# Who normalises the heads of an attention unit: two and two, or one and three

## The chip, the cores and the metric

The kernel runs on the 8 cores of one Trainium2 chip. All cores run the same program on their own tokens, with no exchange between them. The metric is the device time of the slowest core in microseconds (us). A core has five engines that run their own instruction lists side by side and wait for each other by semaphores: TensorE (PE) multiplies matrices and turns tiles, VectorE (DVE) and ScalarE (ACT) do elementwise work, GpSimd (POOL) helps with elementwise work on data in the on-chip memory SBUF, and SyncE (SP) starts transfers. TensorE writes to the eight banks of a second on-chip memory, PSUM.

## The reference, cut to what matters

One encoder layer with two parallel mixers on 4096 tokens of width 1024:

```
h = rms_norm(x, norm_g);  proj = h @ w_in
q, k, v, z_a, u_b, z_b, g_a, g_b = split(proj)
# per block of 128 queries: keys of the block before, the block itself and the block after
scores = q . k / 8 - slope_h * |t - s|          (masked outside a window of 128)
m = max(max(scores), sink);  p = exp(scores - m)
denom = sum(p) + exp(sink - m)
attn = (p @ v) / denom * silu(z_a)
pool = group means of u_b (windows 2, 4, 8, 16) - u_b, mapped, scaled, * silu(z_b)
x = x + (sigmoid(g_a) * (attn @ w_a) + sigmoid(g_b) * (pool @ w_b)) @ w_out
out = rms_norm(x, final_norm_g)
```

There are 8 query heads and 2 key/value heads. The division by `denom` is the place that this case is about.

## The kernel before, in words

Each core owns 512 tokens (4 blocks of 128) and a halo of one block on both sides. Tensors lie with features on the partitions and tokens along the free dimension. All products are made in a split form: every operand is a high part `hi` (rounded) and a low part `lo = value - hi`, and three matmuls hi*hi + hi*lo + lo*hi go into one PSUM bank (lines 1044 to 1046). The weights come as 52 tiles, one after the other (`TILES`). A tile is loaded by SyncE, its high part is written by ScalarE (line 491) and its low part by VectorE (line 717).

The program has three long stretches. First comes the input: norm, keys, values, queries and `za`. Then come nine steps (`STEPS`), of which the first eight each hold one attention unit. A unit is one block of 128 queries with one key/value head, so four query heads, numbered j = 0 to 3; units count from 0 to 7 (`UNITS` = 8). Each step also has a dense tile of the pooling branch (`u`, `zb`), so that TensorE has matmuls to do while the other engines do the softmax. Last come the gates, the branch projections (`ab`) and the output projection.

The order on each engine is written out by hand. In step s, and with n = s for the unit that starts and n = s-1 for the one that is finished:

- TensorE computes the scores of unit s (lines 1137 and 1139), two banks in turn, with parts of the dense tile between them. Heads 0 and 1 come first. Head 2 uses the bank of head 0 again, so it waits until VectorE has read that bank (`max_done`). Then come the transposes of unit s-1 (`turn_p`, line 1152), which wait for `norm_dve` and `norm_act`, more dense matmuls, and the products with the values of unit s-1 (`values`, lines 1164 and 1165), which wait for `pt_lo_done`.
- VectorE reads the scores bank, adds the bias and takes the maximum, head by head (`maxima`, line 865). Then it writes the low parts of the transposed probabilities of unit s-1 (`probs_lo`, line 892), a weight tile's low part (line 717), in some steps `gate_mixed` (line 924), and then `normalise` of unit s: it adds the sink's term to the row sums (line 879), takes the reciprocal (line 882) and multiplies the probabilities of heads 0 and 1 by it (line 886). After that come `output_sum` of unit s-1 (line 899, which waits for `low_read` from ScalarE), and at the start of the next step the read of a dense bank (line 815) and the next unit's maxima.
- ScalarE copies the transposed probabilities of unit s-1 (`probs_hi`, line 605), makes the exponentials of unit s (line 593), copies the lower half of the value product (`take_low`, line 615), and multiplies heads 2 and 3 by the reciprocal (`normalise`, line 624). Then come `pooled_his` (line 640) in even steps, and at the start of the next step `pool_out_hi` (line 644) and the tanh of the gate (line 581) where there is a `zb` tile, the high parts of weight tiles (line 491), and the next `probs_hi`.
- GpSimd makes the window sums of the pooling branch in odd steps (line 423), and some products and low parts (lines 435, 440, 446, 451).

The probabilities `p` lie in SBUF as float32, 128 partitions by 384 keys for each head; the trace calls their buffer `arena_f`.

Of the kernel before, what the change touches and what calls it, by code (L numbers as in the profile page):

```python
# [20 lines left out]
ALU = mybir.AluOpType  # L21
# [8 lines left out]
G = 4  # L30
# [53 lines left out]
def build(nc, x, x_t, w_in_t, w_ab_t, w_out_t, pool_w, attn_sink, pool_scale, norm_g_t, final_g,  # L84
          edge_mask, edge_counts, out):
    with ExitStack() as ctx:
        def sb(name, shape, dt=F32):
            return ctx.enter_context(nc.sbuf_tensor(name, shape, dt))

        def sem(name):  # L90
            return ctx.enter_context(nc.semaphore(name))
# [31 lines left out]
        row_sum = sb("row_sum", [P, 2, G])  # L123
# [14 lines left out]
        p = arena_f[:, 0:2 * G * 3 * P].rearrange("p (b h k) -> p b h k", b=2, h=G)  # L138
# [86 lines left out]
        norm_dve = sem("norm_dve")  # L225
# [256 lines left out]
        def _(act):  # L482
# [136 lines left out]
            def normalise(n):  # L619

                act.wait_ge(den_done, 2 * n + 2)
                for j in range(2, G):
                    pj = p[:, n % 2, j, :]
                    ins = nc.scalar.activation(pj, pj, ACT.Copy, scale=row_sum[:, n % 2, j:j + 1])
                ins.then_inc(norm_act, 1)
# [47 lines left out]
            for s in range(len(STEPS)):  # L673
                finish(STEPS[s - 1] if s else HEAD_TILES[-1:])
                if s:
                    probs_hi(s - 1)
                if s >= 3 and s % 2 == 1:
                    attention_hi((s - 3) // 2)
                if s < UNITS:
                    exps(s)  # L680
                if s:
                    take_low(s - 1)
                if s < UNITS:
                    normalise(s)
                if s >= 2 and s % 2 == 0:
                    pooled_his(s // 2 - 1)
# [23 lines left out]
        def _(dve):  # L710
# [166 lines left out]
            def normalise(n):  # L877
                dve.wait_ge(exp_done, n + 1)
                nc.vector.tensor_tensor(row_sum[:, n % 2, :], row_sum[:, n % 2, :],
                                        sink_term[:, n % 2, :], ALU.add).then_inc(den_done, 1)  # L880
                dve.wait_ge(den_done, 2 * n + 1)
                nc.vector.reciprocal(row_sum[:, n % 2, :], row_sum[:, n % 2, :]).then_inc(den_done, 1)
                dve.wait_ge(den_done, 2 * n + 2)
                for j in range(2):
                    pj = p[:, n % 2, j, :]
                    ins = nc.vector.tensor_scalar(pj, pj, row_sum[:, n % 2, j:j + 1], None, ALU.mult)
                ins.then_inc(norm_dve, 1)

            def probs_lo(n):
                for kt in range(3):  # L890
# [100 lines left out]
            for s, tiles in enumerate(STEPS):  # L991
                last = STEPS[s - 1][-1] if s else None
                if s and last[0] == "zb":
                    read_dense(last)
                if s == UNITS:
                    finish(STEPS[s - 1])
                if s < UNITS:
                    maxima(s)
                if s and last[0] == "u":
                    read_dense(("u_end", last[1]))  # L1000
                if s:
                    probs_lo(s - 1)
                if s == 0:
                    silu(HEAD_TILES[-1])
                    split(INDEX[HEAD_TILES[-1]] + SPLITS)
                    read_dense(tiles[-1])
                elif s < UNITS:
                    finish(STEPS[s - 1])
                if tiles[0][0] == "mix":
                    gate_mixed(tiles[0][1])  # L1010
                if s < UNITS:
                    normalise(s)
                if s and tiles[-1][0] == "u":
                    read_dense(tiles[-1])
                if s == UNITS:
                    output_sum(s - 1)
                if s >= 2 and s % 2 == 0:
                    pooled(s // 2 - 1)
                if 0 < s < UNITS:
                    output_sum(s - 1)  # L1020
# [303 lines left out]
```

## Time and profile before

Three runs took 349.99 us in the median (349.9 to 350.64). The profiled execution took 349.74 us.

| | value |
|---|---|
| profiled execution, device time | 349.74 us |
| its span on the slowest core (core 1) | 348.0 us |
| spans of all cores | 346.5 to 348.0 us |
| mean granted TensorE clock, all cores | 0.988 to 0.997 of full |
| VectorE busy | 217.3 us (62%) |
| ScalarE busy | 155.4 us (45%) |
| GpSimd busy | 65.2 us (19%) |

All times that follow count from the first instruction of core 1. The steps with attention units lie between about 78 and 167 us. The busy shares are means over the whole span: between 118 and 128 us VectorE is busy for 9.30 of 10 us, and over the span for 62%. Matmuls are pipelined, so a matmul's row shows a duration that reaches into the next one; the distance between the starts of two rows (their pitch) says more than a duration. The same holds in a smaller measure for VectorE and ScalarE.

### The profile page before, as it was taken

Reading aid. Unit: us, or ns where it says so; the run is one execution under the profiler, and the core shown is the slowest. Engines: PE = TensorE matmul, PEld = TensorE weight load, DVE = VectorE, ACT = ScalarE, POOL = GpSimd, SP = SyncE. Lnnn points to the kernel's source line nnn. Section 1 sums busy time; section 2 is a strip of 40 time slices with the busy share of each in tenths; the row PEclk is TensorE's granted clock in tenths of the full one; section 3 lists DMA queues with packets and bytes.
Section 4 is the critical chain, followed back from the end, with each engine's and each line's share of the span. In section 5 each row is a group of like instructions: output and inputs, shape, how many; then the busy total and the mean of one; then the engine's idle time right before and its main releaser. Section 6 shows DMA issues by size and latency. Waiting matters only on the chain.

```text
span 348.0 us, 4197 instructions; the slowest of 8 cores (346.5 to 348.0 us)
## 1 busy us (share of the span) xinstructions
PE 333.6 (96%) x1596; PEld 275.6 (79%) x1596; DVE 217.3 (62%) x347; ACT 155.4 (45%) x274; POOL 65.2 (19%) x58
## 2 busy tenths in 40 slices
PE   6999999999999999999999999999999999999991
PEld 3787787889898897988688888888888888888881
DVE  2698699758798989989655435353535353512166
ACT  3593456436668767776352322313132332312142
POOL 1070890000205438066420000000000000000031
PEclk9999999999999999999999999999999999999998
DMA  7971313222001121102374551313232332230015
GB/s 192 273 264 62 121 63 95 93 85 99 8 8 54 62 69 61 66 5 70 113 205 164 175 181 60 122 61 121 69 115 81 101 114 77 110 123 0 0 51 192
DMA packets 12213, 34.67 MB, mean 100 GB/s; under 512 B 2336, under 2 KB 2848, under 8 KB 12192
## 3 DMA queue, kind: packets, MB, share of 16 engines
q1 hardware_dynamic: 12048, 34.39, 30.7%
q8 instruction: 13, 0.21, 0.2%
q14 instruction: 8, 0.07, 0.1%
q10 hardware_dynamic: 144, 0.00, 0.0%
HBM read 32.29 MB, written 2.10 MB: 99 GB/s over the span
## 4 chain that ended last, share of the span: by engine, by line
PE 74%; DVE 14%; DMA 3%; ACT 3%; issue 3%; SPq 1%; POOL 1%; POOLq 0%; DVEq 0%
PE bank L1044 22%; PE bank L1046 22%; PE bank L1045 22%; DMA arena_f<-in_x_t 3%; DVE w_lo L717 3%; PE bank L1152 3%; DVE h_lo L723 2%; PE bank L1137 2%; DVE k_lo L821 1%; PE bank L1139 1%; PE bank L1164 1%; PE bank L1165 1%; DVE u L752 1%; ACT h_hi L496 1%; DVE arena_f L815 1%
## 5 line engine op out<-in xcount | busy, mean ns | idle before, releaser
L1044 PE MATMUL bank<-h_hi,w_hi 128*128 128x512 f32 (+1 forms) x288 | 107.8, 374 | 1.2 <-DVE w_lo L717 1.2
L1046 PE MATMUL bank<-h_hi,w_lo 128*128 128x512 f32 (+1 forms) x288 | 106.7, 370 | 0.0
L1045 PE MATMUL bank<-h_lo,w_hi 128*128 128x512 f32 (+1 forms) x288 | 106.7, 370 | 0.0
L717 DVE TENSOR_TENSOR w_lo<-raw,w_hi 128x1024 fp32r<-128x1024 f32 (+1 forms) x52 | 63.0, 1218 | 52.6 <-ACT w_hi L491 52.6
L1044 PEld LDWEIGHTS bank<-h_hi,w_hi 128*128 128x128 f32 x288 | 54.3, 188 | 11.1 <-DVE w_lo L717 1.9
L1046 PEld LDWEIGHTS bank<-h_hi,w_lo 128*128 128x128 f32 x288 | 54.3, 189 | 9.9
L1045 PEld LDWEIGHTS bank<-h_lo,w_hi 128*128 128x128 f32 x288 | 54.3, 189 | 9.3
L491 ACT ACTIVATE w_hi<-raw 128x1024 fp32r<-128x1024 f32 (+1 forms) x52 | 51.0, 989 | 20.1 <-PE bank L1046 20.1
L473 POOL TENSOR_TENSOR y_rstd<-y_ms,minus_half 128x1 f32<-128x1 f32 x4 | 2.6, 661 | 162.3 <-DVE y_ms L953 162.2
L587 ACT ACTIVATE arena_f<-arena_f 128x512 f32<-128x512 f32 x16 | 10.1, 632 | 45.5 <-DVE arena_f L815 45.5
L815 DVE TENSOR_TENSOR arena_f<-bank,rstd_row 128x512 f32<-128x512 f32 x26 | 17.8, 685 | 18.6 <-PE bank L1046 18.6
L1046 PE MATMUL bank<-w_hi,arena_r 128*128 128x512 f32 x64 | 25.3, 395 | 0.0
L1045 PE MATMUL bank<-w_lo,arena_r 128*128 128x512 f32 x64 | 25.2, 394 | 0.0
L1044 PE MATMUL bank<-w_hi,arena_r 128*128 128x512 f32 x64 | 25.2, 394 | 0.0
L629 ACT ACTIVATE arena_r<-arena_f 128x512 fp32r<-128x512 f32 x8 | 5.1, 632 | 42.5 <-DVE arena_f L937 42.5
L865 DVE CUSTOM_DVE_ANT_0 arena_f<-bank,bias 128x384 f32<-128x384 f32 x32 | 17.1, 553 | 6.6 <-PE bank L1139 6.2
L934 DVE SCALAR_TENSOR_TENSOR arena_f<-arena_f,bank 128x512 f32<-128x512 f32 x16 | 10.3, 683 | 16.1 <-PE bank L1046 16.1
L593 ACT ACTIVATE arena_f<-arena_f,minus_max 128x384 f32<-128x384 f32 x32 | 19.3, 618 | 1.7 <-DVE minus_max L870 1.7
L605 ACT ACTIVATE arena_r<-bank 128x512 fp32r<-128x512 f32 x24 | 12.6, 599 | 9.1 <-PE bank L1152 9.1
L723 DVE SCALAR_TENSOR_TENSOR h_lo<-arena_f,g_col,h_hi 128x768 fp32r<-128x768 f32 x8 | 12.1, 1535 | 6.3 <-ACT h_hi L496 6.3
L892 DVE TENSOR_TENSOR arena_r<-bank,arena_r 128x512 fp32r<-128x512 f32 x24 | 15.0, 679 | 0.3
L1046 PEld LDWEIGHTS bank<-w_hi,arena_r 128*128 128x128 f32 x64 | 12.1, 188 | 2.8
(143 smaller groups left out, 523.7 us busy)
## 6 DMA issues: line engine op xcount, KB each, us to landing
raw<-in_w_in SPq DMA_DIRECT2D x32, 512.0 KB, 3.3
raw<-in_w_ab SPq DMA_DIRECT2D x8, 512.0 KB, 3.6
raw<-in_w_out SPq DMA_DIRECT2D x8, 512.0 KB, 3.3
arena_f<-in_x_t SPq DMA_DIRECT2D x8, 384.0 KB, 11.0
arena_f<-in_x SPq DMA_DIRECT2D x4, 512.0 KB, 5.2
out<-arena_f SPq DMA_DIRECT2D x8, 256.0 KB, 2.1
raw<-in_w_in SPq DMA_DIRECT2D x4, 256.0 KB, 7.0
g_final<-in_final_g SPq DMA_DIRECT2D x1, 512.0 KB, 12.6
```

Of the source, the lines that this page charges most:

```text
L491: nc.scalar.activation(w_hi[:, w % SPLITS, 0:n], raw[:, w % RAWS, 0:n], ACT.Copy).then_inc(split_hi, 1)
L593: nc.scalar.activation(pj, pj, ACT.Exp, bias=minus_max[:, n % 2, j:j + 1], accum_out=row_sum[:, n % 2, j:j + 1])
L605: nc.scalar.activation(pt_hi[kt], t_bank[kt][:, :], ACT.Copy).then_inc(pt_hi_done, 1)
L717: nc.vector.tensor_tensor(w_lo[:, w % SPLITS, 0:n], raw[:, w % RAWS, 0:n], w_hi[:, w % SPLITS, 0:n].bitcast(F32), ALU.subtract).then_inc(s ...
L723: nc.vector.scalar_tensor_tensor(h_lo[:, k, :], xt[:, k, :], g_col[:, k:k + 1], h_hi[:, k, :].bitcast(F32), ALU.mult, ALU.subtract).then_i ...
L815: nc.vector.tensor_tensor(dst, src, rstd, ALU.mult).then_inc(dense_read, 1)
L865: nc.vector.tensor_tensor_reduce(p[:, n % 2, j, :], bank[j % 2][:, 0:3 * P], bias[:, kv * G + j, :], 1.0, -3.0e38, ALU.add, ALU.max, row_m ...
L892: nc.vector.tensor_tensor(pt_lo[kt], t_bank[kt][:, :], pt_hi[kt].bitcast(F32), ALU.subtract).then_inc(pt_lo_done, 1)
L1044: nc.tensor.matmul(dst, a[0], b[0], start=start, stop=False)
L1045: nc.tensor.matmul(dst, a[0], b[1], start=False, stop=False)
L1046: return nc.tensor.matmul(dst, a[1], b[0], start=False, stop=stop)
L1152: ins = nc.tensor.transpose(t_bank[kt][:, j * P:(j + 1) * P], p[:, n % 2, j, kt * P:(kt + 1) * P], ident[:, :])
```

## The change

In `normalise` the probabilities of head 1 are multiplied by ScalarE and not by VectorE. VectorE's semaphore `norm_dve` now comes from its single instruction (head 0), and `norm_act` from ScalarE's third.

```
@@ ScalarE, normalise(n)
                 act.wait_ge(den_done, 2 * n + 2)
-                for j in range(2, G):
+                for j in range(1, G):
                     pj = p[:, n % 2, j, :]
                     ins = nc.scalar.activation(pj, pj, ACT.Copy, scale=row_sum[:, n % 2, j:j + 1])
                 ins.then_inc(norm_act, 1)
@@ VectorE, normalise(n)
                 dve.wait_ge(den_done, 2 * n + 2)
-                for j in range(2):
-                    pj = p[:, n % 2, j, :]
-                    ins = nc.vector.tensor_scalar(pj, pj, row_sum[:, n % 2, j:j + 1], None, ALU.mult)
-                ins.then_inc(norm_dve, 1)
+                nc.vector.tensor_scalar(p[:, n % 2, 0, :], p[:, n % 2, 0, :], row_sum[:, n % 2, 0:1], None,
+                                        ALU.mult).then_inc(norm_dve, 1)
```

VectorE's order at the end of step 3 (unit 3) and the start of step 4, before: the gate of the pooling branch, the row sums, the two products, `output_sum` of unit 2, the read of a `zb` bank, and the first maximum of unit 4.

```order
L924 SCALAR_TENSOR_TENSOR arena_f<-bank,half_scale,arena_f 128x512
L879 TENSOR_TENSOR row_sum<-row_sum,sink_term 128x4
L882 RECIPROCAL row_sum<-row_sum 128x4
L886 TENSOR_SCALAR arena_f<-arena_f,row_sum 128x384 x2
L899 SCALAR_TENSOR_TENSOR prod<-bank,prod 64x512
L815 TENSOR_TENSOR arena_f<-bank,rstd_row 128x512
L865 ISA arena_f,row_max<-bank,bias 128x384
```

The same place after the change (the lines behind the change are two lower in number):

```order
L922 SCALAR_TENSOR_TENSOR arena_f<-bank,half_scale,arena_f 128x512
L879 TENSOR_TENSOR row_sum<-row_sum,sink_term 128x4
L882 RECIPROCAL row_sum<-row_sum 128x4
L884 TENSOR_SCALAR arena_f<-arena_f,row_sum 128x384
L897 SCALAR_TENSOR_TENSOR prod<-bank,prod 64x512
L815 TENSOR_TENSOR arena_f<-bank,rstd_row 128x512
L865 ISA arena_f,row_max<-bank,bias 128x384
```

One `TENSOR_SCALAR` is gone, and nothing changes its place. The other seven units are the same in this.

ScalarE's order at the same place, as a difference; `po_hi` is the pooling branch's output, and `scratch` takes the tanh of a gate.

```order
 L596 ACTIVATE sink_term<-sink_term 128x4
 L615 ACTIVATE prod<-bank 64x512
-L624 ACTIVATE arena_f<-arena_f,row_sum 128x384 x2
+L624 ACTIVATE arena_f<-arena_f,row_sum 128x384 x3
 L644 ACTIVATE po_hi<-arena_f 128x512
 L581 ACTIVATE scratch<-arena_f 128x512
```

One `ACTIVATE` of 128 by 384 is added behind the copy of line 615 and ahead of all that the next step needs from ScalarE. The instructions of TensorE, GpSimd and SyncE and their order stay as they are.

## Rows read from the trace of the kernel before

**Rows 1.** The page, busy time of TensorE, its share of the span, instructions.
```profile
PE 333.6 (96%) x1596; PEld 275.6 (79%) x1596; DVE 217.3 (62%) x347; ACT 155.4 (45%) x274; POOL 65.2 (19%) x58
```

**Rows 2.** The waits: who waited for whom, us in total, times, the longest.
```profile
PE bank L1137 <- DVE row_max L865: 1.4, 2, 1.1
...
ACT arena_r L605 <- PE bank L1152: 9.1, 7, 2.8
```

**Rows 3.** The timeline of TensorE: start, duration, instruction [idle before, who ended it].
```profile
117.23 0.29 PE L1045 MATMUL bank<-h_lo,w_hi 128*128 128x264 f32 x1
117.36 0.28 PE L1046 MATMUL bank<-h_hi,w_lo 128*128 128x264 f32 x1
...
117.87 0.44 PE L1137 MATMUL bank<-arena_r,qa 128*128 128x384 f32 x1 [0.24 <-DVE row_max L865]
...
138.25 0.28 PE L1046 MATMUL bank<-h_hi,w_lo 128*128 128x264 f32 x1
...
139.66 0.44 PE L1137 MATMUL bank<-arena_r,qa 128*128 128x384 f32 x1 [1.13 <-DVE row_max L865]
```

**Rows 4.** The timeline of VectorE, unit 3 and step 4.
```profile
114.75 1.07 DVE L886 TENSOR_SCALAR arena_f<-arena_f,row_sum 128x384 f32<-128x384 f32 x1
115.74 0.41 DVE L886 TENSOR_SCALAR arena_f<-arena_f,row_sum 128x384 f32<-128x384 f32 x1
116.07 0.68 DVE L899 SCALAR_TENSOR_TENSOR prod<-bank,prod 64x512 f32<-64x512 f32 x1
```

**Rows 5.** The timeline of VectorE, unit 5 and step 6.
```profile
135.74 1.08 DVE L886 TENSOR_SCALAR arena_f<-arena_f,row_sum 128x384 f32<-128x384 f32 x1
...
136.74 1.20 DVE L886 TENSOR_SCALAR arena_f<-arena_f,row_sum 128x384 f32<-128x384 f32 x1
137.86 0.67 DVE L899 SCALAR_TENSOR_TENSOR prod<-bank,prod 64x512 f32<-64x512 f32 x1
```

**Rows 6.** The timeline of GpSimd, the window sums beside these.
```profile
114.56 1.04 POOL L423 TENSOR_TENSOR sums<-sums 128x512 f32<-128x512 f32 x1
...
135.55 1.05 POOL L423 TENSOR_TENSOR sums<-sums 128x516 f32<-128x516 f32 x1
...
136.68 1.04 POOL L423 TENSOR_TENSOR sums<-sums 128x512 f32<-128x512 f32 x1
```

**Rows 7.** All instructions of one line: duration ns least/median/most, first and last start.
```profile
L886 DVE TENSOR_SCALAR arena_f<-arena_f,row_sum x16: 407/420/1210, 85.2 to 158.5; 128x384 f32<-128x384 f32 x16
...
L624 ACT ACTIVATE arena_f<-arena_f,row_sum x16: 600/604/619, 85.2 to 158.5; 128x384 f32<-128x384 f32 x16
```

**Rows 8.** The timeline of ScalarE, units 3, 5 and 7.
```profile
114.78 0.59 ACT L615 ACTIVATE prod<-bank 64x512 f32<-64x512 f32 x1 [1.18 <-PE bank L1165]
...
117.38 0.63 ACT L581 ACTIVATE scratch<-arena_f 128x512 f32<-128x512 f32 x1 [0.47 <-DVE arena_f L815]
...
119.68 1.57 ACT L605 ACTIVATE arena_r<-bank 128x512 fp32r<-128x512 f32 x3 [0.53 <-PE bank L1152]
...
135.67 0.59 ACT L615 ACTIVATE prod<-bank 64x512 f32<-64x512 f32 x1 [1.18 <-PE bank L1165]
...
157.95 1.11 ACT L624 ACTIVATE arena_f<-arena_f,row_sum 128x384 f32<-128x384 f32 x2
...
160.89 0.63 ACT L581 ACTIVATE scratch<-arena_f 128x512 f32<-128x512 f32 x1 [1.31 <-DVE arena_f L815]
```

**Rows 9.** The timeline of TensorE in step 8, the last step.
```profile
160.75 0.49 PE L1152 MATMUL bank<-ident,arena_f 128*128 128x128 f32 x3
...
165.80 0.50 PE L1164 MATMUL bank<-arena_r 128*128 128x512 f32 x1
166.14 0.39 PE L1165 MATMUL bank<-arena_r 128*128 128x512 f32 x1
```

**Rows 10.** The timeline of GpSimd, the window sums of unit 7's step.
```profile
158.40 2.42 POOL L423 TENSOR_TENSOR sums<-sums 128x520 f32<-128x520 f32 x2
```

**Rows 11.** The timeline of VectorE, `output_sum` beside them.
```profile
159.59 0.67 DVE L899 SCALAR_TENSOR_TENSOR prod<-bank,prod 64x512 f32<-64x512 f32 x1
```

## The prediction

> **What bounds the kernel now.** I read the page first. TensorE is busy for 333.6 us of its span, 96%, the others for 19 to 79% [rows 1]. The reader is to see that TensorE sets the time, and that another engine's work can bring a gain only where TensorE waits for it. So the waits come next, those of TensorE alone. In the steps with attention units only one line of it waits long enough to be listed: the scores (line 1137) wait for VectorE's maxima, 1.4 us in two waits, the longest 1.1 us [rows 2]. It does not wait for the normalised probabilities. The change can therefore not pay by making those ready sooner. It can pay by what stands behind them on VectorE.
>
> The timeline of TensorE shows where the two waits lie: at 117.87 us (step 4) and at 139.66 us (step 6) [rows 3]. Both are head 2 of a unit, which wants the bank that head 0's maximum must first have read. The loss is larger than the idle time listed. Matmuls of 264 columns start 0.13 us apart (117.23, 117.36). From 117.36 to the next start it is 0.51 us, so 0.38 us are lost; from 138.25 to 139.66 it is 1.41 us, so 1.28 us are lost [rows 3].
>
> Then I followed VectorE back from each wait. In step 4, `output_sum` (line 899) starts at 116.07, and the scores' matmul 1.80 us later [rows 3, 4]. In step 6 it starts at 137.86, and the matmul again 1.80 us later [rows 3, 5]. In these 1.80 us VectorE reads a `zb` bank and takes head 0's maximum without a pause, so an earlier start of line 899 is an earlier matmul by as much. What stands right in front of line 899 is the pair of products of line 886, one of which the change takes away.
>
> **The change part by part.** VectorE loses 8 of 16 products of 128 by 384. Their median is 420 ns and their longest 1210 ns [rows 7]. What one is worth is the distance between its start and the start of what follows. In unit 3 the first product runs 1.07 us from 114.75, and the second 0.41 us from 115.74, followed 0.33 us later by line 899 [rows 4]. In unit 5 both are long: 1.08 us from 135.74 and 1.20 us from 136.74, with line 899 after 1.12 us [rows 5]. The reason is in GpSimd's rows. A window sum runs from 114.56 to 115.60, one from 135.55 to 136.60 and one from 136.68 to 137.72 [rows 6]. Each long product starts inside one of them and ends 0.2 us after it ends: the product waits until GpSimd's instruction is over. The short one starts when GpSimd has nothing running. So one product taken away is worth 0.33 us in unit 3 (it is the second, unblocked place that goes) and 1.12 us in unit 5 (the second blocked place goes).
>
> After the change line 899 can start at 115.74 and at 136.74. It also waits for ScalarE's copy of line 615, which ends at 115.37 (114.78 + 0.59) and at 136.26 (135.67 + 0.59) [rows 8]. Both are early enough, by 0.37 and 0.48 us; these margins are what is late next. So the matmuls come 0.33 and 1.12 us earlier. TensorE could take 0.38 and 1.28, so both shifts are used in full and some 0.05 and 0.16 us of waiting are left.
>
> A third term is small. In step 8 a matmul with the values takes 0.50 us beside 0.39 us of the next one, a stop of 0.11 us inside [rows 9]. It waits for the low parts of the probabilities. These wait for ScalarE's copies, and ScalarE stood idle for 1.31 us before the tanh of line 581, until VectorE had read the last `zb` bank at 160.89 [rows 8]. That read stands behind unit 7's products too. With one of them gone the read is about 1.1 us earlier (the spacing of unit 5, as GpSimd runs window sums there as well, [rows 10]). I take all 0.11 us.
>
> ScalarE gains 8 copies of 384 columns. One takes 600 to 619 ns alone [rows 7], but two take 1.11 us, so another adds 0.51 us (1.11 - 0.60) [rows 7, 8]. That is 4.1 us of work in eight units, and I cost it at nothing, for three reasons. First, `turn_p` waits for it: in unit 7 the copies end at 159.06 (157.95 + 1.11), and the transposes start at 160.75, so 1.69 us of cover against 0.51 us [rows 8, 9]. Second, behind it come the tanh and the weight splits before the next `probs_hi`. In unit 3, the tightest, ScalarE stands idle 0.47 us before line 581 and 0.53 us before line 605, 1.00 us together [rows 8]. TensorE's own 0.33 us come off, which leaves 0.67 us against 0.51 us. Third, in unit 7 the cover is the 1.31 us before line 581, of which the earlier read takes up to 1.1 us, but then line 581 starts when the copies are done, still about 0.8 us earlier than now. If the cover of a unit were gone, that unit would pay up to 0.51 us.
>
> In the other units (0, 1, 2, 4, 6) TensorE lists no wait for VectorE, and VectorE waits for TensorE's scores; a product less gives it more idle time and TensorE nothing.
>
> The sum is 0.33 + 1.12 + 0.11 = 1.56 us. Its upper end is the whole loss, 0.38 + 1.28 + 0.11 = 1.77 us. Its lower end is 0.33 us, if the blocked place is not recovered (below). I take 1.56, since the spacings are read at the very places. The profiled execution took 349.74 us; 348.18 is left. The median of the runs shown is 0.25 us higher, so I forecast 348.4 us.
>
> By the Trainium skill the move goes the wrong way. Its page "Perfetto Trace Analysis" (Optimizing Scalar/DVE Operations) says that an operation with a DVE performance mode is faster there, and that moving work to Scalar may make sense only if DVE is saturated. "VectorE: DVE Perf Modes" (The TRN2 errata) prices it: an estimate from its table for 384 columns at double rate is 0.26 us for DVE and 0.51 us for ScalarE. This trace agrees with the second price (0.51) and shows 0.33 us for the first where GpSimd is idle [rows 4], but 1.12 us beside a window sum [rows 5]. By the page's price each stop would give back 0.26 us, and the kernel would take about 349.5 us.
>
> **The rivals.**
>
> A: The block passes on. GpSimd's second sum runs until 137.72, and line 899 starts then whatever stood before it. Then only step 4 pays, 0.33 us, and the time is 349.99 - 0.33 = 349.7 us. For it speaks that every product beside a sum was held. Against it, line 899 took 0.67 us at 159.59 while GpSimd ran two sums from 158.40 to 160.82, the same as 0.68 in unit 3 with GpSimd idle [rows 4, 10, 11].
>
> B: A product is worth only its unblocked spacing, 0.33 us, in both steps. This would be so if the product left in unit 5 were held until the later of the two sums: GpSimd could take its turn first. The gain is 0.66 us and the time 349.3 us. The first product of the pair did get its turn between the sums now (it ended at 136.82, [rows 5, 6]), which speaks against it.
>
> C: Nothing is gained. The 1.56 us come back as another wait, such as a weight tile or ScalarE's copies, since TensorE arrives earlier everywhere. The time is 350.0 us. No row has a wait of this size just behind step 6, but a part of it could return.
>
> D, slower: ScalarE becomes the bound at line 605. It decides when the added copy exceeds a unit's idle time there, 1.00 us in unit 3 and 1.31 us in unit 7 [rows 8], plus what the values have in hand. If every unit paid its 0.51 us, it would be 4.1 us against 1.56 us gained, so 349.99 + 2.5 = 352.5 us; four units paying it would already be 0.5 us slower, 350.5. Before line 605 ScalarE now waits for TensorE in 7 of 8 units, 9.1 us in all [rows 2], which is more than twice the 4.1 us added, so this is unlikely.
>
> **How the numbers follow.** I give my forecast 0.70, A 0.08, B 0.07, C 0.08 and D 0.07. A difference below 0.2%, 0.7 us, is about what a measurement of this kernel cannot tell from none. Faster by more than that holds my forecast and about half of B: 0.74. Within it are A, C and the other half of B: 0.19. Slower is 0.07. The forecast's own range is 347.9 to 348.9 us. The full range goes to 347.8 below (the upper sum, 1.77, less a little for a different run) and to 349.9 above, so that it takes in A and B and leaves out D and most of C.
>
> **What would show it.** In the profile after: the product beside the window sum in unit 5 should still take about 1.1 us, and line 897 (899 before) should follow after 1.0 us at about 136.4 (0.33 earlier from step 4). The wait of line 1137 for the maxima should fall from 1.4 us to less than 0.2 us. ScalarE's three copies should take 1.6 us, with the idle time before line 605 down by about 0.5 us in each unit but not gone. VectorE should be less busy by about 4.2 us: the products that go are the second ones, six at 0.33 us of spacing and those of units 5 and 7 at 1.12. The forecast is wrong if line 897 starts no earlier against the scores, if TensorE lists a wait on `turn_p` or the values, or if the wait for a weight tile grows by what step 6 gives back.

## The result and the profile after

The changed kernel takes 348.66 us in the median of 5 runs, the kernel before 350.1 us in 5 runs on the same chip. The ratio is 0.9946 with a 95% interval of 0.9933 to 0.996, so the gain is 1.4 to 2.3 us. The forecast for the median was 348.4 us. The profiled execution took 348.46 us, before 349.74 us; for it 348.18 was worked out. In some executions (two of these five) a core pair has a granted clock of about 0.91 and not 0.99 and the time is 363 us or more; all ratios here leave these out, all losses are read on cores with the usual clock, and of the kernel with units 0, 1, 2, 4 and 6 there is no other execution, so it has no ratio.

| | before | after |
|---|---|---|
| profiled execution | 349.74 us | 348.46 us |
| span of the slowest core | 348.0 us (core 1) | 346.7 us (core 0) |
| VectorE busy | 217.3 us | 213.9 us |
| ScalarE busy | 155.4 us | 159.1 us |
| scores wait for the maxima | 1.4 us, 2 times | not listed |
| TensorE's loss between 70 and 180 us | 3.50 us | 1.93 us |

The last row is worked out from TensorE's timeline on core 0 (the attention steps and the first gate tiles), and it is the measure that the experiments below use. Each distance from one start to the next is taken, less the usual distance for that shape (0.234 us for 512 columns, 0.123 for 264, 0.175 for 384, 0.109 for 128), and what is over 0.04 us is summed. It is the same to about 0.05 us from core to core in all runs but one (named below), while whole runs scatter by 0.3 us and more. The difference is 1.57 us.

The page's first part after the change, busy us (share of the span) x instructions:

```profile
PE 334.1 (96%) x1596; PEld 275.3 (79%) x1596; DVE 213.9 (62%) x339; ACT 159.1 (46%) x282; POOL 65.9 (19%) x58
```

TensorE is as busy as before [rows 1]; ScalarE has 8 instructions more, VectorE 8 fewer. The waits of TensorE after the change, who waited for whom, us in total, times, longest:

```profile
PE bank L1205 <- POOL ident L354: 1.6, 1, 1.6
PE bank L1042 <- DVE w_lo L717: 1.2, 2, 0.7
PE bank L1075 <- ACT h_hi L496: 1.0, 2, 0.6
PE bank L1112 <- DVE u L779: 0.8, 1, 0.8
```

The line of the scores (1137 before, 1135 now) is gone from it, where [rows 2] had 1.4 us. The timeline of TensorE at the two places (start, duration, instruction):

```profile
116.81 0.28 PE L1044 MATMUL bank<-h_hi,w_lo 128*128 128x264 f32 x1
117.00 0.44 PE L1135 MATMUL bank<-arena_r,qa 128*128 128x384 f32 x1
...
137.37 0.28 PE L1044 MATMUL bank<-h_hi,w_lo 128*128 128x264 f32 x1
137.66 0.44 PE L1135 MATMUL bank<-arena_r,qa 128*128 128x384 f32 x1
```

The distances are 0.19 and 0.29 us, where they were 0.51 and 1.41 [rows 3]. So 0.06 and 0.16 us are left of losses of 0.38 and 1.28. In step 8 the stop of 0.11 us among the matmuls with the values [rows 9] is gone too; the two at its place now start 0.23 us apart:

```profile
163.78 0.39 PE L1162 MATMUL bank<-arena_r 128*128 128x512 f32 x1
164.01 0.39 PE L1163 MATMUL bank<-arena_r 128*128 128x512 f32 x1
```

VectorE in steps 4 and 6:

```profile
114.21 1.07 DVE L884 TENSOR_SCALAR arena_f<-arena_f,row_sum 128x384 f32<-128x384 f32 x1
115.20 0.68 DVE L897 SCALAR_TENSOR_TENSOR prod<-bank,prod 64x512 f32<-64x512 f32 x1
...
134.87 1.08 DVE L884 TENSOR_SCALAR arena_f<-arena_f,row_sum 128x384 f32<-128x384 f32 x1
135.86 0.67 DVE L897 SCALAR_TENSOR_TENSOR prod<-bank,prod 64x512 f32<-64x512 f32 x1
```

Each product that stayed is still held by a window sum (1.07 and 1.08 us), and line 897 follows 0.99 us after its start in both. Before, the pair took 1.32 and 2.12 us until line 899 [rows 4, 5]. From line 897 to the scores' matmul it is 1.80 us (115.20 to 117.00, 135.86 to 137.66), as it was before. GpSimd beside unit 5, both sums in one row and then the second by itself:

```profile
134.68 2.17 POOL L423 TENSOR_TENSOR sums<-sums 128x516 f32<-128x516 f32 x2
137.51 1.30 POOL L451 TENSOR_TENSOR po_lo<-arena_f,po_hi 128x512 fp32r<-128x512 f32 x1 [0.66 <-ACT po_hi L644]
```
```profile
135.81 1.05 POOL L423 TENSOR_TENSOR sums<-sums 128x512 f32<-128x512 f32 x1
```

The two window sums run until 136.85. Line 897 starts 0.05 us after the second has started, ends inside it and takes its usual 0.67 us: it is not held.

### The profile page after: what moved, and what is told of

Its sections match the earlier page's. It is cut to its first block, busy times and chain, and to the rows that moved or that the text cites. A ratio compares the mean times of both kernels' runs of the same rounds, so it can differ in the third digit from the quotient of the medians.

```text
span 346.7 us, 4197 instructions; the slowest of 8 cores (344.4 to 346.7 us)
## 1 busy us (share of the span) xinstructions
PE 334.1 (96%) x1596; PEld 275.3 (79%) x1596; DVE 213.9 (62%) x339; ACT 159.1 (46%) x282; POOL 65.9 (19%) x58
## 4 chain that ended last, share of the span: by engine, by line
PE 78%; DVE 10%; DMA 3%; issue 3%; ACT 3%; SPq 1%; POOL 1%; POOLq 0%; DVEq 0%
PE bank L1042 23%; PE bank L1044 23%; PE bank L1043 23%; PE bank L1150 3%; DMA arena_f<-in_x_t 3%; DVE w_lo L717 2%; DVE h_lo L723 2%; PE bank L1135 2%; PE bank L1137 2%; PE bank L1163 2%; PE bank L1162 2%; DVE k_lo L821 1%; DVE u L752 1%; ACT h_hi L496 1%; POOL x_rstd L374 1%
## 5 line engine op out<-in xcount | busy, mean ns | idle before, releaser
L717 DVE TENSOR_TENSOR w_lo<-raw,w_hi 128x1024 fp32r<-128x1024 f32 (+1 forms) x52 | 63.9, 1235 | 53.0 <-ACT w_hi L491 52.9
```

Source lines behind the costliest of these rows:

```text
L717: nc.vector.tensor_tensor(w_lo[:, w % SPLITS, 0:n], raw[:, w % RAWS, 0:n], w_hi[:, w % SPLITS, 0:n].bitcast(F32), ALU.subtract).then_inc(s ...
```

## The experiments

**Which units pay?** Head 1 goes to ScalarE only in three units:

```
-                for j in range(2, G):            # ScalarE
+                for j in range(1 if n in (3, 5, 7) else 2, G):
-                for j in range(2):               # VectorE
+                for j in range(1 if n in (3, 5, 7) else 2):
```

> Head 1 goes to ScalarE in units 3, 5 and 7 alone; the other units stay as before. My theory (the gain is made only where a VectorE product stands beside a window sum and TensorE waits behind it) expects the whole gain: the listed wait of the scores for the maxima (1.4 us before) gone, the losses of 0.38 and 1.28 us down to below 0.1 and 0.2, and the time 1.4 to 1.6 us below before. The rival (every one of the eight products gives its share, 1.4 us over 8) expects three eighths of it, about 0.5 us. A rival by which ScalarE's load in the other units costs something expects this kernel to be faster than the full change.

The ratio to before is 0.9949 (0.9927 to 0.9972), and the loss 1.93 us, exactly that of the full change. Three units make the whole gain. The next kernel is the complement, with the condition `n not in (3, 5, 7)`.

> Head 1 goes to ScalarE in units 0, 1, 2, 4 and 6 alone, the complement of the run before. My theory expects no change, within 0.1 us of before, with the wait of the scores for the maxima again at 1.4 us in two places. The rival (every product counts) expects five eighths of the gain, 0.9 us. If ScalarE's added copies cost anything, this run is slower than before.

This kernel has no ratio; its profile settles it. Its waits and timeline of TensorE, core 0:

```profile
PE bank L1137 <- DVE row_max L865: 1.4, 2, 1.1
```
```profile
139.07 0.44 PE L1137 MATMUL bank<-arena_r,qa 128*128 128x384 f32 x1 [1.14 <-DVE row_max L865]
```

Both waits are back in full and the loss is 3.50 us, the same as before to the hundredth (3.48 to 3.52 on cores 0 to 5). Five products taken off VectorE are worth nothing. Nor do five copies more on ScalarE cost anything.

**Is it the window sums that make a product expensive?** Both kernels with the sums cut short, so that they leave out all but 8 columns of each window sum:

```
-                    nc.gpsimd.tensor_tensor(dst, src[:, 0:width], src[:, step:step + width],
+                    nc.gpsimd.tensor_tensor(dst[:, 0:8], src[:, 0:8], src[:, step:step + 8],
```

> The kernel before, with GpSimd's window sums cut to 8 columns each, so the sums of the pooling branch are left out for all other columns; every wait and instruction stays. My theory (the long products were held by the window sums) expects both products of each unit at about 0.42 us, the low part of the weight tile in unit 3 at 1.22 us and not 1.97, no listed wait of the scores, and the time 1.6 to 1.8 us below before with the pair still on VectorE. The rival (the load on VectorE is what matters, the block is incidental) expects a gain of at most half of that, and 1 us products that stay.

The ratio is 0.9941 (0.9917 to 0.9964), about 2 us faster than before with the pair still on VectorE, and the loss is 1.50 us. All instructions of line 886 on the slowest core (duration ns least/median/most), and the pair of unit 5 on VectorE's timeline:

```profile
L886 DVE TENSOR_SCALAR arena_f<-arena_f,row_sum x16: 411/418/423, 85.1 to 155.6; 128x384 f32<-128x384 f32 x16
```
```profile
134.96 0.75 DVE L886 TENSOR_SCALAR arena_f<-arena_f,row_sum 128x384 f32<-128x384 f32 x2
135.72 0.68 DVE L899 SCALAR_TENSOR_TENSOR prod<-bank,prod 64x512 f32<-64x512 f32 x1
```

The longest product takes 423 ns, where it was 1210 [rows 7]. TensorE's stops at the scores of steps 4 and 6 and at the values of step 8 are gone altogether. That is 2.00 us of loss, where I had expected 1.6 to 1.8, because a restart of 0.11 us behind each of the two waits went with them. One part of the expectation missed: `w_lo` in unit 3 stayed at 1.97 us. What held it was GpSimd's `attention_lo` (line 440, 109.55 to 110.84 there, `w_lo` from 109.96), which this edit leaves at its full width.

> The changed kernel with the same short window sums (left out but for 8 columns). My theory expects it within 0.2 us of the run before it, since without the block TensorE has nothing left to wait for in steps 4 and 6: the change is then worth nothing. The rival (a product less on VectorE pays for itself) expects it another 0.5 us or more below the kernel with short sums and the pair on VectorE.

The ratio is 0.9943 (0.9914 to 0.9972), and the loss 1.49 us against 1.50. Without the sums in the way the change is worth nothing. This settles the theory: a product less on VectorE pays only because the window sums make VectorE late, and not by VectorE's load. In step 6 the distance that goes is itself a wait for GpSimd (1.12 us). In step 4 it is an unheld product's 0.33 us, which pays since holds ahead of it (the first product took 1.07 us) had made VectorE late.

**How much more can ScalarE carry?** Copies added behind the three in every unit; for two:

```
+        spare = sb("spare", [P, 4, 3 * P])
                 ins.then_inc(norm_act, 1)
+                for i in range(2):
+                    nc.scalar.activation(spare[:, i, :], h_hi[:, 0, 0:3 * P].bitcast(F32), ACT.Copy,
+                                         scale=row_sum[:, n % 2, 3:4])
```

> The changed kernel with one more copy per unit, 0.51 us. Idle time before line 605 is 0.26 and 0.37 us in units 3 and 5 and 0.80 to 0.94 in units 1, 2, 4 and 6. My theory: in step 5 (unit 4's copies, 0.94 us idle) ScalarE is still in time, VectorE keeps its turn in front of the window sum, and the cost is below 0.3 us. If the cost is proportional to the copies (rival D), it is about half of what two cost, 0.9 us.

> The changed kernel with two more ScalarE copies of 128 by 384 in every unit, right behind the three (they read a constant part of h_hi and write a spare buffer that nobody reads). That is 1.02 us more per unit, where the changed kernel has 0.26 us (unit 3) to 0.94 us idle before line 605 in units 1 to 6. By my theory ScalarE's lateness is partly absorbed by what the values and the next unit have in hand, so this costs 0 to 0.5 us. Rival D (ScalarE is the bound as soon as its idle time before line 605 is used up) expects the overrun of each unit on the clock, about 2 us in sum.

> The same with four more copies, 2.04 us per unit. ScalarE is idle for about 3.9 us in two steps of the changed kernel (0.93, 1.18, 0.26 and 1.54 us), and 4.1 us are added, so here ScalarE must have become the bound of the steps: both theories expect it slower, by 2 to 6 us, with TensorE waiting at the values or the scores. If it is not, I have misread where ScalarE's cover lies.

| copies more per unit | ratio to before (interval) | TensorE's loss |
|---|---|---|
| 0 (the change) | 0.9946 (0.9933 to 0.996) | 1.93 us |
| 1 | 0.9961 (0.9947 to 0.9975) | 2.06 us |
| 2 | 1.0005 (0.9993 to 1.0018) | 3.68 us |
| 4 | 1.0103 (1.0085 to 1.0121) | 7.44 us (6.60 on cores 4 and 6) |

One copy costs 0.13 us, the second 1.62 us, so the cost is no rate for each copy. The 0.13 us are a stop of 0.10 us in step 8 that is back, and some hundredths. My expectation of at most 0.5 us for two was wrong, and D's figure of about 2 us met the time. But for about half of it the profile shows another mechanism than D's. TensorE waits with two copies more:

```profile
PE bank L1138 <- DVE row_max L868: 0.9, 1, 0.9
```

This is step 6 again, the very wait that the change removes. VectorE and GpSimd in step 5 with two copies more:

```profile
132.61 2.11 DVE L720 TENSOR_TENSOR w_lo<-raw,w_hi 128x1024 fp32r<-128x1024 f32 x1
```
```profile
132.59 1.05 POOL L424 TENSOR_TENSOR sums<-u 128x518 f32<-128x518 f32 x1
```

And in the changed kernel:

```profile
132.48 1.21 DVE L717 TENSOR_TENSOR w_lo<-raw,w_hi 128x1024 fp32r<-128x1024 f32 x1
```
```profile
132.48 2.12 POOL L423 TENSOR_TENSOR sums<-u 128x518 f32<-128x518 f32 x1
```

The two start together, and one of them waits for the other. In the changed kernel VectorE has its turn first (1.21 us) and GpSimd's sum takes 2.12 us. With two copies more it is the other way round: the sum takes 1.05 us and VectorE's `w_lo` 2.11, 0.9 us late. It was so on all eight cores: with two copies more GpSimd's sum starts 0.01 to 0.05 us ahead, in the changed kernel the two starts lie within 0.01 us. A shift of a few hundredths goes with 0.9 us.

To tell this from D, GpSimd's sum was made to wait for that `w_lo`:

```
                 pool.wait_ge(dense_read, dense_index(("u_end", g)))
+                if g == 2:
+                    pool.wait_ge(split_lo, split_count(INDEX[("u", g)] + SPLITS))
```

> The changed kernel with two more copies per unit, and one wait more: in step 5 GpSimd starts its window sums only when VectorE's low part of that step's weight tile is done. With two more copies alone, GpSimd's first window sum of step 5 started 0.02 us ahead of VectorE's w_lo (132.59, 132.61), which then took 2.11 us and not 1.21, and the wait of the scores was back at 0.94 us. My new theory: that lost turn, and not ScalarE as a bound, is the larger part of what two copies cost. It expects w_lo at 1.21 us again, the listed wait of 0.94 us gone, and the time 0.8 to 1.1 us below the run without the added wait (349.3 at most). Rival D (ScalarE's overrun itself) expects no more than 0.2 us of it back.

The ratio is 0.9993 (0.9977 to 1.0009) and the loss 3.09 us, so 0.59 us of 1.75 came back: less than I expected, more than D's 0.2. (The times alone would not tell: the interval overlaps that of two copies more.) VectorE and TensorE's waits of this kernel:

```profile
134.24 1.21 DVE L722 TENSOR_TENSOR w_lo<-raw,w_hi 128x1024 fp32r<-128x1024 f32 x1
...
136.03 0.62 DVE L884 TENSOR_TENSOR row_sum<-row_sum,sink_term 128x4 f32<-128x4 f32 x1
...
136.90 1.08 DVE L889 TENSOR_SCALAR arena_f<-arena_f,row_sum 128x384 f32<-128x384 f32 x1
```
```profile
PE bank L1140 <- DVE row_max L870: 0.3, 1, 0.3
```

`w_lo` is short again, and 0.32 us of the wait's 0.94 remain: the delayed sum (135.58 to 136.63) now holds the row sums of line 884 for 0.62 us instead of 0.34. So most of the 0.31 us by which step 6 still loses more than in the changed kernel is the same contest at another place (0.28 us).

An estimate for two copies more, step by step from TensorE's timeline, is then this. Step 6 loses 0.93 us more than in the changed kernel, of which 0.90 is the lost turn. Step 8 loses 0.5 us more (0.27 and 0.11 us of it are waits before and inside the products with the values, whose low parts VectorE writes late, behind ScalarE's copies), and two other score waits 0.1 to 0.2 us each. This second part, some 0.8 us, fits rival D, though no run isolates it. Both were at work. With four copies TensorE waits in five steps for the scores (2.6 us) and 1.1 us for the values. ScalarE then has an idle time before its copies of the transposed probabilities in one unit only (0.30 us), so there it is the bound.

**What is left behind the units.** The largest loss that remains in this stretch is the wait for the weight tile `ga 1` (0.59 us and a restart). Its split was moved ahead, in this form on both engines:

```
                 if s:
                     probs_hi(s - 1)              # VectorE: probs_lo(s - 1)
+                if s == UNITS:
+                    split(INDEX[("ga", 0)] + SPLITS)
...
-            finish(STEPS[-1])
+            gate_tanh(("ga", 0))                 # VectorE: read_dense(("ga", 0))
```

> The changed kernel with the split of the weight tile ga 1 (both halves) moved ahead in the last step: on ScalarE ahead of take_low of unit 7, where it stands idle for 3 us, and on VectorE ahead of output_sum, where it stands idle for 1.45 us. This is aimed at the largest wait that is left behind the units (0.42 us listed at line 1042, 0.59 us of loss and 0.11 us of restart). I expect 0.6 to 0.7 us less than the changed kernel, and that wait gone; the rival is that the matmuls of the pooling map before it, which wait for output_sum's followers, come later by as much, and nothing is gained.

The ratio is 0.9948 (0.993 to 0.9966), and the loss 1.66 us, so 0.27 us gained and not 0.65. The wait for `ga 1` is gone; in its place the `mix` matmul waits:

```profile
PE bank L1046 <- POOL arena_r L446: 0.3, 1, 0.3
```
```profile
163.93 1.23 DVE L719 TENSOR_TENSOR w_lo<-raw,w_hi 128x1024 fp32r<-128x1024 f32 x1 [0.60 <-ACT w_hi L491]
165.18 0.69 DVE L899 SCALAR_TENSOR_TENSOR prod<-bank,prod 64x512 f32<-64x512 f32 x1
```

`output_sum` could start at 164.76 (ScalarE's copy of line 615, 164.17 + 0.59) and starts at 165.18 behind `w_lo`; what the mix waits for follows from it. The rival was right for 0.4 us of it. The time shows no gain over the change (0.9946); only the loss does.

With head 0 of units 3, 5 and 7 on ScalarE as well (`range(0 if n in (3, 5, 7) else 1, G)`, no product on VectorE and no wait for one there):

> The changed kernel with head 0 too on ScalarE in units 3, 5 and 7, without the early split. Together with the early split it lost no time in steps 4 and 6 any more. I expect the same here: the 0.16 and 0.28 us of loss gone, 0.3 to 0.4 us less than the changed kernel, with the wait for the weight tile behind the units as it was (0.4 us).

A single execution stands for its time, 348.81 us, which says little beside an expected 0.35 us. The loss is 1.60 us, so 0.33 us less than the change, as expected: nothing is lost in steps 4 and 6, a stop of 0.10 us is back in step 8, and the wait for the tile is 0.40 us.

> The early split, and in units 3, 5 and 7 head 0 also on ScalarE, so that VectorE has no product there at all. Line 897 can then start as soon as line 615 is done, 0.36 us earlier in step 4 and 0.44 us in step 6, which is more than the 0.16 and 0.28 us still lost there (stop and restart). ScalarE's fourth copy takes 0.51 us of 0.26 and 0.37 us idle time before line 605; by my theory that overrun is absorbed. I expect 1.0 to 1.1 us less than the changed kernel. By rival D the overrun goes on the clock and this is no faster than the early split alone.

The ratio to before is 0.9926 (0.9905 to 0.9948), the lowest of all runs, from two executions (347.17 and 347.48 us), and its interval overlaps that of the change. The loss is 1.17 us, 0.76 less than the change and not 1.0: the mix still waits, as with the early split alone, and a stop of 0.11 us is back in step 8. D's account (no faster than the early split alone, 1.66 us) is wrong here.

> As the run with both (all on ScalarE in units 3, 5 and 7, and the early split), but only ScalarE's half of the split is moved ahead; VectorE's half stays behind output_sum and the pooling. With VectorE's half in front, output_sum started 0.4 us late, and the mix matmul waited 0.36 to 0.49 us for what follows it. I expect that loss to fall to about 0.1 us and the wait for the tile ga 1 to stay gone, so 0.2 to 0.3 us less than that run, about 1.3 us less than the changed kernel. The rival is that VectorE's half comes too late for ga 1 now, and the wait returns there.

This missed. The ratio is 0.9941 (0.9924 to 0.9959) and the loss 1.76 us, 0.6 us more than with both halves in front. The wait of TensorE, and VectorE and GpSimd ahead of it:

```profile
PE bank L1045 <- POOL arena_r L446: 0.8, 1, 0.8
```
```profile
166.32 1.21 DVE L719 TENSOR_TENSOR w_lo<-raw,w_hi 128x1024 fp32r<-128x1024 f32 x1
```
```profile
166.54 2.12 POOL L446 TENSOR_TENSOR arena_r<-sums,arena_r 128x512 fp32r<-128x512 f32 x1 [1.36 <-ACT arena_r L640]
```

`output_sum` did start early. But VectorE's half, which no longer waits for ScalarE, now starts 0.22 us ahead of GpSimd's `pooled_lo` (line 446) and holds it: 2.12 us, where it took 1.29 with both halves in front. The mix matmul waits for just that. The tile `ga 1` was in time, so the rival missed as well. It is the same contest as in step 5, lost this time by the one for whom TensorE waits.

## Why the prediction was right, point by point

- **Where TensorE waits, and what stands in front.** Right. The gain is made in units 3, 5 and 7 alone, shown by the two halves of the change.
- **Step 4, 0.33 us, and step 6, 1.12 us.** 0.32 us (0.38 - 0.06) and 1.12 us (1.28 - 0.16) are measured, and what is left agrees with the 0.05 and 0.16 us named. Line 897's new start by the product's spacing, 1.0 us, is 0.99 us.
- **Step 8, 0.11 us.** The stop [rows 9] is gone: all these matmuls start 0.22 to 0.24 us apart. But it was close. I had the `zb` read 1.1 us earlier, and counted on that. The low parts themselves came only 0.13 us earlier against the matmuls: 1.10 us ahead of the first one with the values (161.75, 162.85), before 0.97 us (163.88, 164.85). The weight splits in front of them took longer (the last point).
- **The sum.** 1.56 us stands against 1.57 in the loss. Its upper end of 1.77 us was too low: it left out the restarts of 0.11 us, and with short sums 2.00 us went.
- **The rivals.** A fell: line 897 ran its usual 0.67 us inside a window sum. B fell: step 6 gave 1.12 us and not 0.33. C fell: the stops behind the units (from 169 us on) sum to 0.85 us in both kernels. D fell for this change: the next point. By an estimate from the prices of the Trainium skill ("VectorE: DVE Perf Modes", The TRN2 errata), 0.26 us for a product, two stops would have given 0.5 us. This trace gave 1.12 us in one of them.
- **ScalarE's copies cost nothing.** Right in the result, since five of them alone left the loss at 3.50 us. The step behind it was partly wrong. I wrote that the idle time before line 605 falls by about 0.5 us in each unit. It fell by 0.50 in units 0, 2, 4 and 6, but by only 0.07, 0.27 and 0.15 in units 1, 3 and 5 (now 0.80, 0.26 and 0.37 us), 2.5 us in sum (9.1 to 6.6), because there ScalarE had idled in front of the tanh too. The second error is the price of an overrun, "up to 0.51 us" for a unit whose cover is gone. It counts ScalarE's own lateness alone. With two copies more a single step lost 0.93 us, although `w_lo` started only 0.04 us later against TensorE's matmuls: the rest is a lost turn against GpSimd.
- **VectorE's busy time.** Predicted 4.2 us less, measured 3.4. Line 717 takes 63.9 us where it took 63.0: in step 8 its two splits took 2.22 us and not 1.41, since they now start while GpSimd works on `po_lo` (158.80 to 160.54). It cost TensorE nothing, with about 0.1 us to spare.

The rows of ScalarE for the point on its copies, unit 3 after the change, beside [rows 8]:

```profile
114.74 1.61 ACT L624 ACTIVATE arena_f<-arena_f,row_sum 128x384 f32<-128x384 f32 x3
116.25 0.62 ACT L644 ACTIVATE po_hi<-arena_f 128x512 fp32r<-128x512 f32 x1
116.78 0.62 ACT L581 ACTIVATE scratch<-arena_f 128x512 f32<-128x512 f32 x1
...
118.80 1.57 ACT L605 ACTIVATE arena_r<-bank 128x512 fp32r<-128x512 f32 x3 [0.26 <-PE bank L1150]
```

The three copies take 1.61 us, 1.6 as predicted, and line 581 no longer waits for VectorE.

## What to carry to other kernels

Price an instruction that you take away by the distance to the next start at the very place where another engine waits behind it, not by its median: here the median was 420 ns and the two places paid 0.32 and 1.12 us, a third 0.11 us, and the five others nothing. When two engines hold each other up, look at which one starts first and by how little; an edit elsewhere that shifts them by some hundredths of a microsecond can hand the turn to the other and cost more than the edit itself. Put the turn in the hands of a wait where it matters, and check whom the loser keeps waiting.

## What the runs showed of the hardware that I had not expected

VectorE's `w_lo` (two inputs in SBUF) and GpSimd's window sum excluded each other as whole instructions, in both directions, with starts 0.05 us apart or less: 1.21 and 2.12 us, or 2.11 and 1.05 us. The Trainium skill says so ("SBUF — State Buffer", Who interferes with whom: issue order decides who blocks); the numbers agree. What I had not expected is how much of a steady kernel's time hangs on it: with GpSimd's sums cut short TensorE lost 2.00 us less in the kernel before, where the change gave 1.57, and the two extra copies on ScalarE, an engine that takes no part in the contest, went with another winner on all eight cores.
